# Final norm of a one-layer encoder, moved beside the last two experts

### What does this kernel compute?

```python
def rms_norm(x, g):
    xf = x.astype(jnp.float32)
    y = xf * lax.rsqrt(jnp.mean(xf * xf, axis=-1, keepdims=True) + RMS_EPS)
    return (y * g.astype(jnp.float32)).astype(x.dtype)

def expert_choice_moe(xn, router, w_gate, w_up, w_down):
    # each of 16 experts picks its top 256 of the 2048 tokens (D = 1024, d_ff = 1024)
    ...
    aff, idx = lax.top_k(jnp.swapaxes(probs, 1, 2), cap)
    xe = xn[bidx, idx]
    hid = jax.nn.silu(jnp.einsum('becd,edf->becf', xe, w_gate)) * jnp.einsum('becd,edf->becf', xe, w_up)
    ye = jnp.einsum('becf,efd->becd', hid, w_down) * aff[..., None].astype(xn.dtype)
    return jnp.zeros_like(xn).at[bidx, idx].add(ye)

h = x
h = h + short_conv_mixer(rms_norm(h, norm_mix[0]), ...)
h = h + memory_cross_attention(rms_norm(h, norm_xattn[0]), ...)
h = h + expert_choice_moe(rms_norm(h, norm_ffn[0]), ...)
return rms_norm(h, norm_final)        # (1, 2048, 1024) float32
```

### What does the change do?

All eight pieces now go through two SBUF buffers on GpSimd's DMA queue, in four pairs, while the last two experts run. ScalarE and VectorE take up a pair at fixed points between their strips (the end of the second and fourth quarter of the last but one expert; the first strip and the end of the second quarter of the last). A buffer's store must land before its next load is issued. The mean of squares is completed by a power of -0.5 on GpSimd in place of a root on ScalarE and a refined reciprocal on VectorE. The last but one expert's scatter waits for the last pair's load; then the rows of both last experts (512) are gathered into buffers of their own. Those of the last but one are normalised at the end of the last expert's fourth quarter; to those of the last VectorE adds the expert's result straight from PSUM, without a scatter. Both sets of rows are written over the output by indirect DMA, those of the last expert last. The loop of the experts before is as it was.

```diff
         PIECES = SEQ // (P * FT)
-        EARLY = 3
-        ROWS = PIECES
-        ORDER = list(range(EARLY)) + [ROWS] + list(range(EARLY, PIECES))
-        loaded = [sem(f"fn_loaded{c}") for c in range(PIECES + 1)]
-        summed, gain_loaded, squares, var_done, root_done, final_chain, normed, stored, rows_stored = (
-            sem("fn_summed"), sem("fn_gain"), sem("fn_squares"), sem("fn_var"), sem("fn_root"), sem("fn_chain"),
-            sem("fn_normed"), sem("fn_stored"), sem("fn_rows_stored"))
-        rows_asked = sem("fn_rows_asked")
-        left = [sem(f"fn_left{c}") for c in range(EARLY)]
+        NEXT_ROWS, LAST_ROWS = PIECES, PIECES + 1
+        loaded = [sem(f"fn_loaded{b}") for b in range(2)]
+        left = [sem(f"fn_left{b}") for b in range(2)]
+        gain_loaded, squares, rstd_done, normed = sem("fn_gain"), sem("fn_squares"), sem("fn_rstd"), sem("fn_normed")
+        next_loaded, next_left, last_loaded, last_left = (
+            sem("fn_next_loaded"), sem("fn_next_left"), sem("fn_last_loaded"), sem("fn_last_left"))
+        row0_made, y_added, eps_added = sem("fn_row0_made"), sem("fn_y_added"), sem("fn_eps_added")
         halves = [[b[:, n * FT * D:(n + 1) * FT * D].rearrange("p (t d) -> p t d", t=FT) for n in range(2)]
-                  for b in (h, xs, vin, w_raw[:, 0:2, :].rearrange("p s n -> p (s n)"))]
-
-        pieces = [halves[0][0], halves[1][0], halves[2][0],
-                  halves[3][0], halves[3][1], halves[2][1], halves[1][0], halves[1][1], halves[0][0]]
-        fn = probs[:, 0:6 * FT * (PIECES + 1)].rearrange("p (v c t) -> p v c t", v=6, t=FT)
-        f_ss, f_var, f_root, f_rstd, f_tmp, f_tmp2 = (fn[:, v] for v in range(6))
+                  for b in (h, xs, vin)]
+        pieces = [(halves[0][0], halves[1][1])[p % 2] for p in range(PIECES)] + [halves[2][0], halves[1][0]]
+        fn = probs[:, 0:3 * FT * (PIECES + 2)].rearrange("p (v c t) -> p v c t", v=3, t=FT)
+        minus_half = primer[:, 6:8]
+        f_ms, f_ms_b, f_rstd = (fn[:, v] for v in range(3))
...
-                    if s == 9:
-                        sp.wait_ge(summed, 1)
-                        sp.wait_ge(aff_done, E)
-                    for c in range(EARLY):
-                        if s == (9, 11, 11)[c]:
-                            sp.dma_start(pieces[c], sum_v[c]).then_inc(loaded[c], STEP)
-                for c in range(EARLY):
-                    sp.wait_ge(normed, FT * (c + 1))
-                    sp.dma_start(out_v[c], pieces[c]).then_inc(left[c], STEP)
-                sp.wait_ge(summed, 2)
-                for c in range(EARLY, PIECES):
-                    if c == EARLY + 1:
-                        sp.wait_ge(rows_asked, 1)
-                        sp.wait_ge(left[1], STEP)
-                        sp.wait_ge(left[2], STEP)
-                    sp.dma_start(pieces[c], sum_v[c]).then_inc(loaded[c], STEP)
-                sp.wait_ge(rows_stored, CB * STEP)
-                for c in range(EARLY, PIECES):
-                    sp.wait_ge(normed, FT * (ORDER.index(c) + 1))
-                    sp.dma_start(out_v[c], pieces[c]).then_inc(stored, STEP)
-                sp.wait_ge(stored, STEP * (PIECES - EARLY))
...
+                def load(p):
+                    pool.dma_start(pieces[p], sum_v[p]).then_inc(loaded[p % 2], STEP)
+
+                def take_rstd(p):
+                    pool.wait_ge(squares, FT * (p + 1))
+                    pool.tensor_scalar(f_ms[:, p, :], f_ms[:, p, :], RMS_EPS, None, ALU.add).then_inc(eps_added, 1)
+                    pool.wait_ge(eps_added, p + 2)
+                    pool.tensor_tensor(f_rstd[:, p, :], f_ms[:, p, :], minus_half, ALU.pow).then_inc(rstd_done, 1)
+
+                def store(p):
+                    pool.wait_ge(normed, FT * (p + 1))
+                    pool.dma_start(out_v[p], pieces[p]).then_inc(left[p % 2], STEP)
+
+                pool.memset(minus_half, -0.5).then_inc(eps_added, 1)
+                pool.tensor_copy(scatter_index[0], index[:, (E - 2) * CB:(E - 1) * CB]).then_inc(index_step, 1)
+                pool.wait_ge(aff_done, E - 1)
+                pool.wait_ge(scattered, (E - 1) * CB * STEP)
+                load(0)
+                load(1)
+                pool.tensor_copy(scatter_index[1], index[:, (E - 1) * CB:E * CB]).then_inc(index_step, 1)
+                for p in range(0, PIECES, 2):
+                    take_rstd(p)
+                    take_rstd(p + 1)
+                    store(p)
+                    store(p + 1)
+                    if p + 2 < PIECES:
+                        for b in range(2):
+                            pool.wait_ge(left[b], (p // 2 + 1) * STEP)
+                            load(p + 2 + b)
+                    if p + 4 == PIECES:
+                        for b in range(2):
+                            pool.wait_ge(loaded[b], PIECES // 2 * STEP)
+                        pool.wait_ge(index_step, 2 * E)
+                        pool.wait_ge(freed, (E - 1) * NF + 2)
+                        for c in range(CB):
+                            pool.indirect_dma_start(sum_d, bass.IndirectOffsetOnAxis(
+                                ap=scatter_index[0][:, c:c + 1], axis=0), y[0][:, c, :], None,
+                                compute_op=ALU.add).then_inc(scattered, STEP)
+
+                pool.wait_ge(scattered, E * CB * STEP)
+                pool.wait_ge(aff_done, E)
+                for p, n, arrived in ((NEXT_ROWS, 0, next_loaded), (LAST_ROWS, 1, last_loaded)):
+                    for c in range(CB):
+                        pool.indirect_dma_start(pieces[p][:, c, :], None, sum_d, bass.IndirectOffsetOnAxis(
+                            ap=scatter_index[n][:, c:c + 1], axis=0)).then_inc(arrived, STEP)
+
+                def rows_to_out(p, n, c, sent):
+                    pool.wait_ge(normed, FT * p + c + 1)
+                    pool.indirect_dma_start(out[0], bass.IndirectOffsetOnAxis(ap=scatter_index[n][:, c:c + 1], axis=0),
+                                            pieces[p][:, c, :], None).then_inc(sent, STEP)
+
+                take_rstd(NEXT_ROWS)
+                for b in range(2):
+                    pool.wait_ge(left[b], PIECES // 2 * STEP)
                 for c in range(CB):
-                    pool.indirect_dma_start(pieces[ROWS][:, c, :], None, sum_d, bass.IndirectOffsetOnAxis(
-                        ap=scatter_index[1][:, c:c + 1], axis=0)).then_inc(loaded[ROWS], STEP)
-                pool.sem_inc(rows_asked, 1)
-                pool.wait_ge(normed, FT * (EARLY + 1))
-                for n in range(1, EARLY):
-                    pool.wait_ge(left[n], STEP)
+                    rows_to_out(NEXT_ROWS, 0, c, next_left)
+                pool.wait_ge(squares, FT * (PIECES + 2))
+                pool.tensor_scalar(f_ms[:, LAST_ROWS, :], f_ms[:, LAST_ROWS, :], RMS_EPS, None, ALU.add).then_inc(
+                    eps_added, 1)
+                pool.wait_ge(eps_added, PIECES + 3)
+                pool.wait_ge(next_left, CB * STEP)
                 for c in range(CB):
-                    pool.indirect_dma_start(out[0], bass.IndirectOffsetOnAxis(ap=scatter_index[1][:, c:c + 1], axis=0),
-                                            pieces[ROWS][:, c, :], None).then_inc(rows_stored, STEP)
-                pool.wait_ge(rows_stored, CB * STEP)
+                    pool.wait_ge(squares, FT * (PIECES + 2) + c + 1)
+                    pool.tensor_tensor(f_ms_b[:, LAST_ROWS, c:c + 1], f_ms_b[:, LAST_ROWS, c:c + 1],
+                                       f_ms[:, LAST_ROWS, c:c + 1], ALU.add).then_inc(eps_added, 1)
+                    pool.wait_ge(eps_added, PIECES + 4 + c)
+                    pool.tensor_tensor(f_rstd[:, LAST_ROWS, c:c + 1], f_ms_b[:, LAST_ROWS, c:c + 1],
+                                       minus_half[:, 0:1], ALU.pow).then_inc(rstd_done, 1)
+                for c in range(CB):
+                    rows_to_out(LAST_ROWS, 1, c, last_left)
+                pool.wait_ge(last_left, CB * STEP)
...
-                def piece_squares(c):
-                    act.wait_ge(loaded[c], STEP if c != ROWS else CB * STEP)
+
+                def piece_squares(p):
+                    if p == NEXT_ROWS:
+                        act.wait_ge(next_loaded, CB * STEP)
+                    else:
+                        act.wait_ge(loaded[p % 2], (p // 2 + 1) * STEP)
                     for t in range(FT):
-                        act.activation(junk[:, 2 * (ORDER.index(c) % 2) + t, :], pieces[c][:, t, :], ACT.Square,
-                                       accum_out=f_ss[:, c, t:t + 1]).then_inc(squares, 1)
-
-                def piece_root(c):
-                    act.wait_ge(var_done, ORDER.index(c) + 1)
-                    act.activation(f_root[:, c, :], f_var[:, c, :], ACT.Sqrt).then_inc(root_done, 1)
+                        act.activation(junk[:, 2 * (p % 2) + t, :], pieces[p][:, t, :], ACT.Square, scale=D ** -0.5,
```

(147 more changed lines are left out.)

### What does the profiler show before the change?

How to read it: one execution, slowest core, us unless ns; L and a number is a source line. 1 busy time by engine, 2 the same in 40 slices (tenths; PEclk the granted TensorE clock), 3 DMA queues, 4 the chain that set the end, 5 groups by cost and what they waited for, 6 DMA issues and landing times. The chain is left out here.

```text
span 2556.1 us, 29750 instructions
## 1 busy us (share of the span) xinstructions
PE 2366.9 (93%) x11942; PEld 2000.3 (78%) x11943; DVE 1365.0 (53%) x1605; ACT 1022.0 (40%) x1191; POOL 170.7 (7%) x143
## 2 busy tenths in 40 slices
PE   7999999999989999999933999999999999999991
PEld 7878888887778788787823888888888888888881
DVE  5344434444344555454365666666666666666564
ACT  4532322222143443444321545444545454454452
POOL 0000000000000000000001011111111111100101
PEclk9999999999999999999965999999999999999995
DMA  7642434343323417142032566666666666666657
GB/s 256 252 161 99 148 116 144 103 148 127 134 87 131 165 51 263 67 185 96 1 140 83 174 218 214 218 214 215 218 214 216 220 211 202 204 214 214 215 189 263
DMA packets 266128, 433.70 MB, mean 170 GB/s; under 512 B 15088, under 2 KB 146192, under 8 KB 266048
## 3 DMA queue, kind: packets, MB, share of 16 engines
q1 hardware_dynamic: 240064, 362.37, 41.3%
q0 software_dynamic: 18560, 69.58, 9.0%
q10 hardware_dynamic: 7424, 0.61, 0.3%
HBM read 372.62 MB, written 59.92 MB: 169 GB/s over the span
## 5 line engine op out<-in xcount | busy, mean ns | idle before, releaser
L90 DVE TENSOR_TENSOR w_lo<-w_raw,w_hi 128x2048 fp32r<-128x2048 f32 x300 | 687.4, 2292 | 661.1 <-ACT w_hi L85 659.5
L85 ACT ACTIVATE w_hi<-w_raw 128x2048 fp32r<-128x2048 f32 x300 | 574.4, 1915 | 696.1 <-PE ps L199 598.9
L1701 PE MATMUL ps<-act_hi,w_hi 128*128 128x512 f32 x1024 | 359.2, 395 | 4.6 <-DVE act_hi L1562 2.7
L1701 PE MATMUL ps<-act_lo,w_hi 128*128 128x512 f32 x1024 | 360.4, 398 | 2.3 <-DVE xs L1605 2.3
L197 PE MATMUL ps<-w_hi,q_hi 128*128 128x512 f32 x800 | 314.2, 393 | 3.5 <-DVE vin L1575 1.4
L199 PE MATMUL ps<-w_hi,q_lo 128*128 128x512 f32 x800 | 311.8, 390 | 0.0
L198 PE MATMUL ps<-w_lo,q_hi 128*128 128x512 f32 x800 | 311.7, 390 | 0.0
L1702 PE MATMUL ps<-act_hi,w_lo 128*128 128x256 f32 x1024 | 287.9, 281 | 0.0
L1702 PE MATMUL ps<-act_lo,w_lo 128*128 128x256 f32 x1024 | 286.5, 280 | 0.0
L1701 PEld LDWEIGHTS ps<-act_lo,w_hi 128*128 128x128 f32 x1024 | 192.5, 188 | 51.9 <-issue 5.0
L1701 PEld LDWEIGHTS ps<-act_hi,w_hi 128*128 128x128 f32 x1024 | 192.7, 188 | 51.0 <-issue 7.3
(11 more groups left out here) (238 smaller groups left out, 3033.1 us busy)
## 6 DMA issues: line engine op xcount, KB each, us to landing
w_raw<-in_moe_w_gate SPq DMA_DIRECT2D x64, 1024.0 KB, 4.8
w_raw<-in_moe_w_up SPq DMA_DIRECT2D x64, 1024.0 KB, 4.8
w_raw<-in_moe_w_down SPq DMA_DIRECT2D x64, 1024.0 KB, 5.0
w_raw<-in_conv_w_in SPq DMA_DIRECT2D x48, 1024.0 KB, 5.1
w_raw<-in_conv_w_out SPq DMA_DIRECT2D x16, 1024.0 KB, 11.4
w_raw<-query_by_keys SPq DMA_DIRECT2D x16, 1024.0 KB, 6.3
w_raw<-values_by_output SPq DMA_DIRECT2D x16, 1024.0 KB, 4.9
h<-in_x SPq DMA_DIRECT2D x6, 2048.0 KB, 10.1
```

Of the source, the lines that this page charges most:

```text
L85: act.activation(self.hi[split], self.raw[raw], ACT.Copy).then_inc(self.hi_done, 1)
L90: dve.tensor_tensor(self.lo[split], self.raw[raw], self.hi[split].bitcast(F32), ALU.subtract).then_inc(self.lo_vector, 1)
L1701: pe.matmul(o, hi[:, k, c], xt[n][:, k, :], start=k == 0, stop=False)
```

### How fast was the old version?

| what | us |
|---|---|
| median of 3 timed runs (2563.63 to 2566.18) | 2564.76 |
| the profiled execution, its own time | 2557.83 |
| its span | 2556.1 |

### What was predicted before the run?

The prediction took TensorE to bound the kernel up to the last expert, with an unhidden tail behind it. About 42 us off the tail less 15 us of stalls is 27 us gained: 2538 us, range 2527 to 2555.

### What happened to the run time?

Change in run time: -1.1%.

The changed kernel takes 2537.18 us (median of 4 runs, 2536.07 to 2538.35), the kernel before 2565.36 us (2563.63 to 2566.18): 28.2 us less, ratio 0.9891 with a 95% interval of 0.9879 to 0.9904. The profiled execution took 2538.18 us, its span is 2536.5 us.

A forecast was written before the change was run, and what follows sets the result against it.

The forecast's parts named there:

- That TensorE bounds the kernel up to its end and an unhidden tail follows, of which some 42 us go: Kernel's end: TensorE busy 48.32 of 50.00 us, then a 53.5 us tail that nothing hides; about 42 us go.
- That 11 to 12 us stay behind TensorE: After TensorE's end: one chain of PSUM add, half-row square, root, scaling, store issue, landing and finish, 11 to 12 us.
- the 1.5 us of the root: In the chain after TensorE's end: the root on GpSimd takes about 1.5 us.
- The scaling of 1.3 us: In the chain after TensorE's end: one row's scaling, given as 1.24 us, counts in full.
- about 1 to finish: After the last store's landing: about 1 us until the kernel ends.
- That the pieces stall TensorE for 15 us: Last two experts: TensorE stalls 2 us at the first point, 5 at the second, 8 at the fourth, together 15.
- The second share: Second point where ScalarE and VectorE take up a pair: TensorE stalls 5 us.
- That the pairs wait for a round trip of store and load (22 us): Between pairs: two buffers force a wait for a 4.0 us store and 8.4 us load, with issuing some 22 us.
- That the fourth point costs 8 us because the scatter's issue stands ahead of the root: Fourth point, last expert: the scatter's issue (5.3 us) stands ahead of the root, so TensorE stalls 8 us.
- The strongest other side: Software-queue transfers beside strips take twice as long, TensorE starves 48 us, about 2571 us; slower by over 0.2% had 0.10.

### Why was the prediction right, and where its steps missed?

The main cause: behind TensorE's last product nothing is left but an add from PSUM, a half-row square, a power and two stores. The tail fell from 54.93 to 14.05 us, and the last two experts gave back 12.5 us of it (traces counted from the scatter of the fourteenth of the sixteen experts, up to which both kernels run the same instructions). With the last expert's rows scattered and gathered again, all else kept, the kernel took 2553.85 us in place of 2537.18; so the larger part of the gain (19.5 of 28.4 us in the traces) is the short way of these rows, and moving the eight pieces is worth 8.9 us net. These shares were measured with the pieces moved first.

- *That TensorE bounds the kernel up to its end and an unhidden tail follows, of which some 42 us go.* Right: 40.9 us went. The 42 has a slip in it: the old tail was counted from the end of the last scaling (53.5 us), the new one from TensorE's end, from which the old one is 54.93 us long. By its own terms (11.24 us left) the forecast would have been 43.7 us.
- *That 11 to 12 us stay behind TensorE.* The chain was right, the size 2 to 3 us too small: 14.05 us. From add to power it came as forecast, 2.8 us from 2522.46 to 2525.29 where 2.9 had been given (the 1.5 us of the root stood in no row of the kernel before; it took 1.0). The scaling of 1.3 us was counted although it hides behind the first store's issue, and the two issues took 3.34 us and not 2.5. The term that was mis-sized is "about 1 to finish": the last store landed at 2531.16, 3.5 us after the start of its issue as forecast, but the span ended 5.3 us later. In these 5.3 us GpSimd's DRAIN runs, 4.88 us. In the kernel before GpSimd's DRAIN took 5.77 us too, but from 2540.1 on, hidden behind the last pieces, and the span ended 0.4 us after the last landing. The Trainium skill ("DMA: Bandwidth & Descriptors", section "Anatomy of one DMA — SWDGE (gpsimd) path") puts about 2.0 us of fixed cost on such a DMA, most of it behind the last byte. The trace does not agree on that last part: the last bytes moved at 2530.8, 0.35 us ahead of the landing, and the measurement decides.
- *That the pieces stall TensorE for 15 us.* Right in the sum, 12.5 us; with the pieces left out (2522.61 us) TensorE's end came at 136.05 us and not at 148.55 after the fourteenth expert's scatter. Wrong in the shares. Forecast were stalls of 2, 5, 0 and 8 us at the four points where ScalarE and VectorE take up a pair. Measured were waits of 1.0 at the first, 1.7 in its wake, 0.7 behind the second, none at the third, and 5.9 us at the fourth, which cost 2.4 us more in slower matmuls; 1.4 us, in the last expert's down product, were there before. The second share was the one mis-sized, 5 us forecast for 0.7.
- *That the pairs wait for a round trip of store and load (22 us).* As the cause of the stalls this step failed, though its size was near: from the first square of the third pair to the landing of the fourth pair's loads 24.6 us passed (2452.88 to 2477.43). The points stood 24.9, 27.0 and 22.3 us apart, and it fitted between them: ScalarE waited for a load once, for 0.3 us, at the first point. What held the strips up is the norm's own work inside the in-order programs: 4.2 to 4.5 us of squares on ScalarE, then VectorE standing still for GpSimd's root (15.7 us in eight waits), then 2 x 2.48 us of scaling, and the next strip's split behind all of it. With squares and scalings on one column, and every transfer and wait kept (2527.41 us), 8.4 of the 12.5 us vanished (9.3 in the trace, 0.9 of them by a quicker pace of the same matmuls in one expert). Only at the fourth point does a load stand in the chain: GpSimd waited 10.2 us for the last one, and its landing released the scatter's issue.
- *That the fourth point costs 8 us because the scatter's issue stands ahead of the root.* The delay was there: the scatter was issued from 2478.22 to 2481.83, and VectorE waited 6.9 us for the root. 5.9 us of waiting and 2.4 us of slower matmuls make 8.3. But only a part hangs on the order: with the root taken first (2533.29 us) the wait fell to 1.6 us, the next one grew to 3.5 us with the clock down behind it in its turn, and 1.7 us was won in all.
- *The clock.* It was not in the forecast. After the idle stretch of 5.9 us the granted clock fell from 1.00 to 0.50 (2.4 to 1.2 GHz), and eight pairs of matmuls took 5.25 us in place of 2.8. The Trainium skill says ("TensorE: Matmul & The Clock Gate", Part 1, "What's actually happening") that throttled is the default state and activity releases it. The trace agrees: the clock was 0.50 from 2490 to 2496, with TensorE at work from 2490.79 on, and 1.00 from 2496.
- *The strongest other side: loads and stores on the software queue twice as long, 2571 us.* It did not come. The pieces' loads landed in 9.0 to 10.7 us where 8.4 had been given, and their stores in 4.8 where 4.0 had. Weight strips did land in up to 8.7 us in place of 5.0, but four are in flight or at hand, and ScalarE, which takes them first, waited for none; with the transfers kept and the engine work gone, TensorE waited for no strip ahead of the last pair.

The tail shrank by 1.1 us less than the 42 forecast, and the stalls were 2.5 us less than the 15: two misses that partly cancelled. That 2538 came within 1 us of 2537.18 is luck in part.

### What carries over to other kernels?

Ask first which data the tail really depends on. Here it is only the last expert's rows, and taking them straight from PSUM, with their old values gathered early, saved a scatter and a gather in series (19.5 us); hiding everything else was worth less than half of that net. Look also at which engine ends the program: GpSimd's DRAIN cost nothing in the kernel before (5.8 us, while other engines still worked), and stood whole at the end in the changed one (4.9 us), where GpSimd works last. Work put into in-order engines beside a busy TensorE costs more than its busy time: a chain ScalarE, GpSimd, VectorE at one place of the program makes VectorE wait for two engines, so put the squares of a pair one point ahead of its scaling; that arrangement was not tried here. And when a stall is shortened, look at the granted clock behind the next one before counting the gain: here 4.5 us won at one place became 1.7 us, as TensorE ran at half clock behind a wait of 3.5 us.

### What did the runs show of the hardware that was not expected?

**GpSimd's DRAIN at the end.** In every kernel GpSimd's sequencer runs a DRAIN after its last wait. It took 4.88 us in the changed kernel, 5.04 with the last rows by scatter, 5.94 without the pieces, and 5.77 in the kernel before. Where GpSimd's stores are the program's last work it stands whole at the end: the span ends 5.7 us after the last bytes in the changed kernel and 6.7 us without the pieces, against 0.8 us in the kernel before, where the last store goes through SyncE's queue and SyncE's DRAIN took 0.01 us. What sets its length wasn't tried.

**Two paces of the same matmuls.** In the loop of the experts, at full granted clock, a pair of matmuls (128x512 and 128x256) is spaced 0.347 us on the mean in some experts and 0.353 in others. The timeline of the kernel before, in two experts: six pairs in 2.08 us, and seven in 2.48.

```profile
1689.86 0.39 PE L1701 MATMUL ps<-act_hi,w_hi 128*128 128x512 f32 x1
...
1691.94 0.39 PE L1701 MATMUL ps<-act_hi,w_hi 128*128 128x512 f32 x1
```

```profile
1619.66 0.40 PE L1701 MATMUL ps<-act_lo,w_hi 128*128 128x512 f32 x1
...
1622.14 0.40 PE L1701 MATMUL ps<-act_lo,w_hi 128*128 128x512 f32 x1
```

An expert so takes 68.6 or 69.4 us without a wait of TensorE that tells them apart. From the first to the fourteenth scatter, 13 experts, the traces show 891.34, 894.67, 899.87 and 902.61 us for the same instructions, up to 11.3 us apart. The changed kernel's profiled run had the slow pace throughout; that of before had the quick one in nine of these thirteen, about 0.87 us each, 7.8 us together, which is about what it ran under its median. What sets the pace is open; it is why the traces were compared from one scatter on.
